# A ring of nine instead of eight places for gathered expert rows, counted through each layer

### What does this kernel compute?

```python
for i in range(DEPTH_2):
    ...
    x = x + _peer(_rmsnorm_2(x, ffn_norm_g[i]), peer_w_q[i], peer_subkeys[i], peer_u[i], peer_v[i])

def _peer(xn, w_q, subkeys, u_tab, v_tab):
    ...
    top_v, pos = lax.top_k(cand, PEER_TOPK)
    idx = jnp.take_along_axis(cidx, pos, axis=-1)
    g = jax.nn.softmax(top_v, axis=-1)
    ...
    def expert_block(args):
        xc, ic, gc = args
        u = jnp.take(u_tab, ic, axis=0)
        h = jnp.einsum("cd,ced->ce", xc, u)
        a = gc.astype(xc.dtype) * jax.nn.gelu(h, approximate=False)
        return jnp.einsum("ce,ced->cd", a, jnp.take(v_tab, ic, axis=0))
```

### What does the change do?

The ring gets nine places. A layer's 256 gathers are counted from 0, and the place is that number modulo nine, so that a gather's place is no longer the same in each unit; the second layer starts again at place 0. `arrival` gives the value that a place's landing semaphore has when a gather has landed. The arena grows from 30,720 to 32,128 floats per partition, and what lay behind the ring moves up. The ninth place lies over the inputs of the convolution, so the first gather into it waits for the convolution's end. Between the layers, the output weights' halves lie in places 0 to 3, the first tile's bias table in places 4 to 6 and the second tile's in 7 and 8 (before: bias in 0 and 1, weights in 2 to 5, bias in 6 and 7), with the waits set to match: the weights' halves wait for all but two and for all of the last weighted sums (before: all but four, all but two), and in the second layer seven gathers (before: six) go out ahead of the wait for the attention's last row maximum.

```diff
-RING = 8
-RING_GROUPS = RING // GROUP
+RING = 9
...
+def place(unit, e):
+
+    return (unit % UNITS * TOPK + e) % RING
+
+
+def arrival(unit, e):
+
+    earlier = (UNITS * TOPK - place(unit, e) + RING - 1) // RING if unit >= UNITS else 0
+    return 16 * (earlier + (unit % UNITS * TOPK + e) // RING + 1)
...
-        arena = sb("arena", [P, 30720])
+        arena = sb("arena", [P, 32128])
...
         ring = at(16, RING, 2 * D)
-        pqT = at(16416, 2, 4, P)
-        diag = at(17440, RING, P)
-        w4 = at(18464, KC, 512)
...
+        pqT = at(18464, 2, 4, P)
+        diag = at(19488, RING, P)
+        w4 = at(20640, KC, 512)
...
-        bias2 = (at(0, HEADS2, BIAS2), at(12304, HEADS2, BIAS2))
-        wo2 = (at(4112, KC, 512), at(8208, KC, 512))
...
+        bias2 = (at(8208, HEADS2, BIAS2), at(14352, HEADS2, BIAS2))
+        wo2 = (at(16, KC, 512), at(4112, KC, 512))
...
-            sp.wait_ge(landed[RING - 1], 32 * UNITS)
+            sp.wait_ge(landed[place(UNITS - 1, TOPK - 1)], arrival(UNITS - 1, TOPK - 1))
             for c in range(2):
-                sp.wait_ge(ring_free, RING + UNITS * TOPK - (4, 2)[c])
+                sp.wait_ge(ring_free, RING + UNITS * TOPK - (2, 0)[c])
                 sp.dma_start(wo2[c], cols(A["attn_w_o_2"], c * 512, 512)).then_inc(wo2_landed, 16)
-            sp.wait_ge(ring_free, RING + UNITS * TOPK)
             sp.dma_start(bias2[1][:, :, 0:SEQ], bass.AP(bias_rows2, 0, [[1, P], [REL, HEADS2], [1, SEQ]])).then_inc(bias2_loaded[1], 16)
...
-                        if unit == UNITS and g == RING_GROUPS - 1:
-                            pool.wait_ge(max2_done, 2 * HEADS2)
-                        if unit == 0 and 0 < g < RING_GROUPS:
+                        if unit == 0 and 0 < g < 4:
                             pool.wait_ge(late_done, g)
+                        if unit == 0 and g == 4:
+                            pool.wait_ge(conv_done, 3)
                         for e in range(g * GROUP, (g + 1) * GROUP):
+                            if unit == UNITS and e == RING - 2:
+                                pool.wait_ge(max2_done, 2 * HEADS2)
                             pool.wait_ge(ring_free, unit * TOPK + e + 1)
                             pool.sem_inc(pool_waited, 1)
-                            pool.indirect_dma_start(ring[:, e % RING], None, A["peer_uv"],
+                            pool.indirect_dma_start(ring[:, place(unit, e)], None, A["peer_uv"],
                                                     bass.IndirectOffsetOnAxis(ap=expert[:, unit % 2, e:e + 1], axis=0))\
-                                .then_inc(landed[e % RING], 16)
+                                .then_inc(landed[place(unit, e)], 16)
...
-            pool.wait_ge(landed[RING - 2], 32 * UNITS)
+            pool.wait_ge(landed[place(UNITS - 1, TOPK - 2)], arrival(UNITS - 1, TOPK - 2))
...
-                        dve.wait_ge(landed[e % RING], 16 * (unit * (TOPK // RING) + e // RING + 1))
+                        dve.wait_ge(landed[place(unit, e)], arrival(unit, e))
```

More of the change, by code:

```diff
@@ L226, in build @@
         root_row = at(26000, SEQ)
-        row_diag2 = at(25856, P)
-        ones2 = at(25984, P)
-        root_row2 = at(26112, P)
+        row_diag2 = at(27392, P)
+        ones2 = at(27520, P)
+        root_row2 = at(27648, P)
         PAD = 8
@@ L251, in build @@
         cu = at(17424, 4, SEQ + 2)
[L252 to L255, removed]
+        cacc = at(24992, 4, SEQ)
+        gate_c1 = at(26880, 4, P)
+        cacc1 = at(27392, 4, P)
+        cT = at(27904, KC, SEQ)
         ring = at(16, RING, 2 * D)
-        pqT = at(16416, 2, 4, P)
-        diag = at(17440, RING, P)
-        w4 = at(18464, KC, 512)
-        scores = at(24320, TILES, 2 * PEER_HEADS, NKEYS)
@@ L262, in build @@
[L262 to L278, removed]
+        pqT = at(18464, 2, 4, P)
+        diag = at(19488, RING, P)
+        w4 = at(20640, KC, 512)
+        scores = at(25856, TILES, 2 * PEER_HEADS, NKEYS)
+        cand = at(24736, TOPK * TOPK)
+        onehot = at(24992, 2, TOPK, TOPK)
+        gate_diag = at(24992, SINGLES * GROUP, P)
+        top_v = at(25504, 2, TOPK)
+        top_i = at(25536, 2, TOPK).bitcast(U32)
@@ L279, in build @@
+        sel_v = at(25568, TOPK)
+        sel_p = at(25584, TOPK).bitcast(U32)
+        sel_i = at(25600, TOPK).bitcast(U32)
+        sel_j = at(25616, TOPK).bitcast(U32)
+        key_ij = at(25632, 2, TOPK)
+        expert = at(25664, 2, TOPK).bitcast(U32)
+        gate_e = at(25696, TOPK)
+        gate = at(25712, 2, TOPK)
+        dot = at(25744, 2, TOPK)
+        act_e = at(25776, 2, TOPK)
+        coef = at(25808, 2, TOPK)
+        SUBK = 30080
         subk = at(SUBK, 16, NKEYS)
         BIAS2 = SEQ + 1
-        bias2 = (at(0, HEADS2, BIAS2), at(12304, HEADS2, BIAS2))
@@ L283, in build @@
-        wo2 = (at(4112, KC, 512), at(8208, KC, 512))
[L284 to L289, removed]
+        bias2 = (at(8208, HEADS2, BIAS2), at(14352, HEADS2, BIAS2))
+        wo2 = (at(16, KC, 512), at(4112, KC, 512))
+        qT = at(20640, KC, SEQ)
+        kT2 = at(22688, 2, SEQ)
+        v2 = at(23200, TILES, 256)
+        probT2 = at(23712, 2, 4 * P)
@@ L292, in build @@
+        prob2 = at(27904, 3, 2, BIAS2)
+        zeros = at(29952, P)
         x_loaded = [sem(f"x_loaded{t}") for t in range(TILES)]
@@ L748, in mix @@
                     for e in range(e0, e0 + GROUP):
-                        nc.scalar.activation(diag[:, e % RING], ident, ACT.Copy, scale=coef[:, b, e:e + 1]).then_inc(diag_done, 1)
+                        nc.scalar.activation(diag[:, place(unit, e)], ident, ACT.Copy, scale=coef[:, b, e:e + 1]).then_inc(diag_done, 1)
                 def gate_diagonals(unit):
@@ L765, in mix_single @@
                     act.wait_ge(ring_free, unit * TOPK + e + 1)
-                    nc.scalar.activation(diag[:, e % RING], gate_diag[:, e - (TOPK - SINGLES * GROUP)], ACT.Copy, scale=act_e[:, b, e:e + 1])\
+                    nc.scalar.activation(diag[:, place(unit, e)], gate_diag[:, e - (TOPK - SINGLES * GROUP)], ACT.Copy, scale=act_e[:, b, e:e + 1])\
                         .then_inc(diag_done, 1)
@@ L1256, in weighted @@
                         for s in range(2):
-                            last = mm(ps[t][:, s * 512:(s + 1) * 512], diag[:, e % RING],
-                                      ring[:, e % RING, D + s * 512:D + (s + 1) * 512],
+                            last = mm(ps[t][:, s * 512:(s + 1) * 512], diag[:, place(unit, e)],
+                                      ring[:, place(unit, e), D + s * 512:D + (s + 1) * 512],
                                       start=False, stop=False, skip_group_check=True)
@@ L1760, in dots @@
                     for e in range(g * GROUP, (g + 1) * GROUP):
-                        dve.wait_ge(landed[e % RING], 16 * (unit * (TOPK // RING) + e // RING + 1))
-                        last = nc.vector.tensor_tensor_reduce(out=ring[:, e % RING, 0:D], in0=xn[:, v // PEER_HEADS],
-                                                              in1=ring[:, e % RING, 0:D], scale=1.0, scalar=0.0,
+                        dve.wait_ge(landed[place(unit, e)], arrival(unit, e))
+                        last = nc.vector.tensor_tensor_reduce(out=ring[:, place(unit, e), 0:D], in0=xn[:, v // PEER_HEADS],
+                                                              in1=ring[:, place(unit, e), 0:D], scale=1.0, scalar=0.0,
                                                               op0=ALU.mult, op1=ALU.add,
```

### What did one profiled run look like?

The page is one execution under the profiler, slowest core; times in us unless marked ns, Lnnn a source line. Parts: engine busy times, 40 slices in busy tenths (PEclk is TensorE's granted clock), DMA queues, the critical chain, the costliest instruction groups (busy, mean ns, idle before and its releaser), DMA issues.

```text
span 1858.9 us, 19404 instructions
## 1 busy us (share of the span) xinstructions
PE 1623.4 (87%) x6414; PEld 959.1 (52%) x6414; DVE 1051.6 (57%) x2712; ACT 555.1 (30%) x1672; POOL 636.3 (34%) x532
## 2 busy tenths in 40 slices
PE   9999999999997888788888779899788889877776
PEld 7888886977443444344444336654343444422222
DVE  4112202137656766666776644766676667676664
ACT  1211000102324333333333333433334333333432
POOL 1000000003434444344544430254444444445542
PEclk9999999999999999999999999999999999999999
DMA  9444338526999999999999995899999999999996
GB/s 253 131 119 163 107 136 295 192 91 277 421 415 420 421 422 420 416 409 417 421 413 410 413 364 213 335 409 413 419 421 421 420 422 414 421 416 416 415 414 289
DMA packets 152034, 641.53 MB, mean 345 GB/s; under 512 B 9972, under 2 KB 49028, under 8 KB 86141
## 3 DMA queue, kind: packets, MB, share of 16 engines
q0 software_dynamic: 74976, 540.92, 70.7%
q1 hardware_dynamic: 76956, 99.37, 16.0%
HBM read 639.14 MB, written 1.11 MB: 344 GB/s over the span
## 4 chain that ended last, share of the span: by engine, by line
PE 41%; DMA 38%; issue 7%; DVE 7%; ACT 4%; POOL 3%; DVEq 0%; POOLq 0%; SPq 0%; ACTq 0%
DMA arena<-in_peer_uv,arena 37%; PE ps L1257 15%; PE ps L896 7%; PE ps L919 4%; DVE arena L1762 4%; POOL arena L587 3%; PE ps L944 2%; PE ps L1135 2%; PE ps L882 2%; PE ps L871 2%; ACT arena L749 1%; PE ps L1191 1%; ACT arena L744 1%; PE ps L1102 1%; PE ps L1094 1%
## 5 line engine op out<-in xcount | busy, mean ns | idle before, releaser
L1257 PE MATMUL ps<-arena 128*128 128x512 f32 x2048 | 956.3, 612 | 210.8 <-ACT arena L749 209.5
L587 POOL DMA_INDIRECT arena<-in_peer_uv,arena x512 | 624.5, 1220 | 1007.2 <-PE ps L1257 556.8
L1762 DVE CUSTOM_DVE_ANT_0 arena<-xn,arena 128x1024 f32<-128x1024 f32 x512 | 627.6, 1226 | 385.0 <-DMA arena<-in_peer_uv,arena 371.6
L1257 PEld LDWEIGHTS ps<-arena 128*128 128x128 f32 x2048 | 377.2, 193 | 729.8 <-issue 384.4
L739 ACT ACTIVATE arena<-arena 128x2 f32<-128x2 f32 x252 | 51.3, 204 | 808.6 <-DVE arena L1762 808.4
L749 ACT ACTIVATE arena<-const,arena 128x128 f32<-128x128 f32 x504 | 174.7, 393 | 8.2
L744 ACT ACTIVATE arena<-arena 128x1 f32<-128x1 f32 x504 | 121.3, 288 | 8.3
L896 PE MATMUL ps<-hT,wbuf 128*128 128x256 f32 x512 | 111.5, 380 | 0.8 <-DMA wbuf<-in_w_in 0.8
L896 PEld LDWEIGHTS ps<-hT,wbuf 128*128 128x128 f32 x512 | 97.1, 190 | 14.2 <-issue 1.2
L1135 PEld LDWEIGHTS ps<-hT,wbuf 128*128 128x128 f32 x768 | 92.9, 192 | 21.5 <-issue 21.5
L1135 PE MATMUL ps<-hT,wbuf 128*128 128x128 f32 x768 | 93.2, 275 | 0.0
(11 more groups left out here) (213 smaller groups left out, 1204.3 us busy)
## 6 DMA issues: line engine op xcount, KB each, us to landing
wbuf<-in_w_in SPq DMA_DIRECT2D x36, 512.0 KB, 6.7
wbuf<-in_w_in SPq DMA_DIRECT2D x7, 2048.0 KB, 8.6
wbuf<-in_peer_w_q SPq DMA_DIRECT2D x6, 2048.0 KB, 20.9
arena<-in_peer_uv,arena POOLq DMA_INDIRECT x512, 12.5
wbuf<-in_conv_w_in SPq DMA_DIRECT2D x3, 2048.0 KB, 7.9
arena<-in_conv_w_in SPq DMA_DIRECT2D x3, 2048.0 KB, 17.5
wbuf<-in_attn_w_qkv SPq DMA_DIRECT2D x3, 2048.0 KB, 28.0
arena<-in_attn_w_o SPq DMA_DIRECT2D x3, 2048.0 KB, 14.6
```

Source lines behind the costliest of these rows:

```text
L587: pool.indirect_dma_start(ring[:, e % RING], None, A["peer_uv"], bass.IndirectOffsetOnAxis(ap=expert[:, unit % 2, e:e + 1], axis=0))\
L1257: last = mm(ps[t][:, s * 512:(s + 1) * 512], diag[:, e % RING], ring[:, e % RING, D + s * 512:D + (s + 1) * 512], start=False, stop=False, ...
L1762: last = nc.vector.tensor_tensor_reduce(out=ring[:, e % RING, 0:D], in0=xn[:, v // PEER_HEADS], in1=ring[:, e % RING, 0:D], scale=1.0, sca ...
```

### How fast was the old version?

| what | value |
|---|---|
| time, median of 3 (lowest to highest) | 1865.13 us (1865.04 to 1865.52) |
| profiled execution: time, span | 1860.68 us, 1858.9 us |
| busy share PE, DVE, ACT, POOL | 87%, 57%, 30%, 34% |
| gathers: number, megabytes of their queue | 512, 540.92 |
| share of the chain that ended last, gathers | 37% |
| share of the chain that ended last, weighted sums on PE (L1257) | 15% |
| GB/s in slices of 46.5 us, within the expert streams | 409 to 422, most 413 to 422 |
| gather, median from issue to landing | 12.5 us |

### Did it help?

New time over old: 0.9986, so close to no change.

| | before | after |
|---|---|---|
| median of 20 executions (lowest to highest) | 1864.45 us (1862.14 to 1866.82) | 1861.59 us (1859.71 to 1863.42) |
| ratio after to before, 95% interval | | 0.9986 (0.998 to 0.9992) |
| profiled execution | 1860.68 us | 1862.0 us |

The kernel became 1.5 to 3.7 us faster. The two profiled executions stand the other way round, so they can't be subtracted as wholes: the one of before was quicker than any of the 20 timed ones of its kernel.

The account below looks back on a forecast made before the run. The prediction took the DMA engines to bound the kernel where the change acts. It summed 2.8 + 1 - 0.5, about 3.3 us saved, to 1861.9 us, range 1857.5 to 1866.5 us.

Parts of the forecast that it names:

- four terms: Dips at both layers' starts filled, 1.4 us each; smaller dips later, 1 us; against them 0.5 us for output weights.
- No added rate in the middle of a layer: Middle of each layer's gather stream: a ninth place lengthens the already full queue, adds no rate and gains nothing.
- The dip at the first layer's start: First layer's stream start: DMA falls to 363 GB/s for 10 us against 421; filling this saves 1.4 us.
- How the dip gets filled: At a layer's start: the ninth gather goes out about 9.4 us earlier, and the stream stays DMA-bound to its end.
- The further 1 us from smaller dips later: Later in the streams: smaller DMA dips may fill too, for another 1 us.
- The second layer's start: Second layer's stream start: DMA falls to 392 GB/s for 20 us; with seven gathers ahead it fills, saving 1.4 us.
- the cost forecast, 0.5 us: Between the layers: the output weights' second half is issued at about 1111.9 instead of 1108.4 us, costing 0.5 us.
- the queue in front of it is full either way: Output weights' second half: the later issue meets a full queue anyway, so only 0.5 us of delay.
- the strongest rival: Output weights' late half takes full landing time, TensorE waits about 2.9 us, filled dips lost: 1868.0 us; chance of slower 0.11.

### Why was the prediction right, and which of its steps were not?

**The main cause of the outcome** is that with nine places kept open from a layer's start, the DMA's pause between the first fill of the ring and its first refills is shorter. The ratio of 0.9986 (0.998 to 0.9992) becomes 1.0003 (0.9994 to 1.0012) when the same kernel, with the new layout and all of its nine places, is held to eight gathers in flight. In the first layer's 10 us from 450 us on, the DMA moved 363 and 331 GB/s in two profiles of the kernel before and 424 GB/s after. The second layer's share is about as large, on weaker evidence (below).

**The time.** Forecast 1861.9 us, measured 1861.59 us; forecast about 3.3 us less, measured 2.6 us by the ratio (1.5 to 3.7 us). A faster kernel was given a chance of 0.43, and a change within 0.2% one of 0.46, which is where the measured ratio fell. That the sum came so near is in part luck: of its four terms, two came to nothing in the runs and one was sized on an unusual execution, as told below.

**No added rate in the middle of a layer: right.** A gather took 2618 ns on average in the middle of the first layer before and 2617 ns after, while its time from issue to landing rose from 12.55 to 15.05 us: the ninth gather waits 2.5 us longer in the queue, which is about one gather's own time. With nothing idle, depth is turned into latency. (The prediction read 420 to 422 GB/s "slice after slice"; the slices within the streams had 409 to 422.) The Trainium skill, "DMA: Bandwidth & Descriptors", section "Where 436 GB/s comes from", derives a ceiling of 435.2 GB/s from the 16 ports into on-chip memory; the 424 GB/s of the fullest 10 us here lie just under it. The same section of the Trainium skill puts the memory's limit per core at about 358 GB/s, a stack's 716 GB/s divided by two cores, and says that it binds for loads from device memory; this kernel, which runs on one core, drew 416 to 419 GB/s over 480 us of gathers, so here the measurement decides.

**The dip at the first layer's start: right in kind, somewhat small in size.** It was put at 1.4 us. With nine open from the start the layer's last gather landed 676.2, 676.3 and 676.5 us after its first went out, in three kernels; with eight 677.6, 678.2 and 678.7 us. That is 1.1 to 2.5 us. The pause differs from execution to execution: the ninth gather went out 19.8 us after the layer's first in the profile that the prediction read, and 21.1 us after it in the two others with eight open.

**How the dip gets filled: this step fell.** The prediction named only the ninth gather's earlier start (9.4 us; counted from the layer's first gather it was 7.5 and 8.8 us against two profiles of the kernel before) and took the stream to be DMA-bound from there on. A kernel with exactly that early gather, but back to eight in flight from the tenth on, took 1.0007 (0.9998 to 1.0016) times the time of the kernel before: no gain. Its tenth gather stood 9.60 us (7.78 us with nine kept open), since it had to wait for the second place to be used up, as with eight; the pause had moved by one gather. And a kernel that starts with eight and then keeps nine took 0.9999 (0.999 to 1.0008). So the ninth place must be open at the start and must stay open behind it. For how long was not tried; in the traces nothing more is gained from a layer's 33rd gather on: from there to the last, the first layer took 585.5 us after and 584.6 to 585.6 us in three profiles with eight open.

**The further 1 us from smaller dips later: mis-sized, it was 0 or less.** From the 33rd landing on nothing was gained in the first layer (numbers just above), and in the second two kernels with nine open took 572.3 and 572.8 us against 570.4 to 572.2 us with eight. Where that second-layer lead goes was not tried.

**The second layer's start: the sum was near, for a dip that was read from an unusual execution, which is luck.** The prediction took 392 GB/s over 20 us to be the dip, and expected it to fill. After the change that stretch shows 367 GB/s. The second tile's attention ended later: the first dot product came 27.7 us after the layer's first gather, against 21.2 us in the profile that the prediction read. A second profile of the kernel before has 25.6 us and 360 GB/s in that stretch, so this delay isn't the change's. (A fixed stretch does not hold the whole pause there: with six gathers instead of seven ahead of the row maxima it shows 407 GB/s, and the 10 us before it 274 GB/s, against 315 GB/s after.) Nor is it the seventh gather: with six ahead, the first dot product still came after 26.3 us. Counted from the first dot product, the layer's last landing came after 647.3 and 647.8 us with nine open and after 649.4 to 650.8 us with eight, about 2 us less. What the profiles show of both layers, about 2 us each, is more than the timed 2.6 us; single executions scatter by 2 us to either side, so the timed ratio is the size, and the profiles tell where it comes from. That about half of it is the second layer's was made likely, not shown by one clean pair: with the ninth gather late in that layer alone, the ratio was 0.9992 (0.9983 to 1.0001) and the median 1863.02 us; with it early in both layers, but six gathers ahead instead of seven, the median on the same chip was 1860.89 us.

**The output weights: the cost forecast, 0.5 us, was 0.** The second half went out right behind the end of the last weighted sum instead of 3.5 us ahead of it, and both halves had landed 1.8 us before TensorE took them up; the path from the last weighted sum to the projection's end took 41.25 us both times. The prediction's account, that the queue in front of it is full either way, held: the longest landing fell from 20.8 to 16.1 us as the issue moved back. Of the strongest rival (2.9 us of waiting there) nothing came true. It had these loads share the gathers' queues; the trace has them in a queue of their own beside the gathers' one, and what they share is the 16 engines.

### What carries over to other kernels?

Where a ring of buffers feeds a saturated DMA queue, another place adds latency and no rate; look for its worth at the stream's start, between the first fill and the first refills, and expect about the length of that pause. It pays only if the place stays open afterwards: an early transfer that is taken out of the depth again moves the pause by one transfer. Before a sum of 1 or 2 us is read from a single profile, compare the profiled execution's time with the timed ones; here it lay 3.8 us under their median, and two of its stretches were not typical.

### What did the runs show of the hardware?

Two executions of the same program differed by 4.55 us (1860.68 and 1865.23 us) with the same instructions. The slower one's trace has waits on VectorE that the trace puts to no engine (1.8 us in front of the last product of the convolution, 1.4 us in the second tile's attention). In that attention TensorE stood 2.06 us, and its granted clock had a mean of 0.71 over 10 us, against 1.00 in the faster one, where it stood at most 1.07 us there; in the profile after it stood 3.56 us, and the mean was 0.54. Of the eight profiles, all but the first show the wait in the convolution and a granted clock below 0.8 in that stretch of the attention. What these waits are was not found out, nor how much of the delay is the clock's.
